# Output projection of a two-mixer layer: the mixers' parts summed in separate PSUM banks and scaled by tokens, transposes two tiles behind

**Profiler page.** How to read it: one execution, slowest core, us unless ns; L and a number is a source line. 1 busy time by engine, 2 the same in 40 slices (tenths; PEclk the granted TensorE clock), 3 DMA queues, 4 the chain that set the end, 5 groups by cost and what they waited for, 6 DMA issues and landing times.

```text
span 3231.9 us, 44319 instructions; the slowest of 8 cores (3178.3 to 3231.9 us)
## 1 busy us (share of the span) xinstructions
PE 2731.1 (85%) x14899; PEld 1310.6 (41%) x14899; DVE 1777.4 (55%) x2671; ACT 714.9 (22%) x1249; POOL 718.8 (22%) x569
## 2 busy tenths in 40 slices
PE   1416878988738799899999999998789999999994
PEld 1216534444313344444444444443334444444441
DVE  6756334667757666515445454546724554545458
ACT  1237323333325444330000101010110000010100
POOL 3725322355524322200000000001310000000004
PEclk9998989989958999999999999999989999999997
DMA  9976888899863833555555555555675555555554
GB/s 216 213 182 165 154 142 161 152 161 153 142 173 54 183 131 131 134 77 77 79 79 79 73 78 73 78 79 78 178 138 76 79 79 78 79 71 77 75 79 182
DMA packets 343352, 378.48 MB, mean 117 GB/s; under 512 B 53520, under 2 KB 285776, under 8 KB 331104
## 3 DMA queue, kind: packets, MB, share of 16 engines
q0 software_dynamic: 263024, 207.63, 48.2%
q1 hardware_dynamic: 80112, 168.02, 16.0%
HBM read 508.18 MB, written 75.04 MB: 180 GB/s over the span
## 4 chain that ended last, share of the span: by engine, by line
PE 67%; DMA 12%; DVE 7%; POOL 5%; issue 4%; ACT 2%; SPq 1%; POOLq 1%; DVEq 0%; ACTq 0%
PE PS L1736 26%; PE PS L1761 26%; DMA SB<-w_ada 4%; PE PS L1684 4%; PE PS L1030 2%; DMA SB<-w_in 2%; PE PS L1049 2%; PE PS L569 2%; PE PS L1041 2%; DMA SB<-w_ff 2%; POOL SB L437 1%; DMA SB<-rec 1%; POOL SB L1652 1%; DMA SB<-w_out 1%; DMA ys<-SB 1%
## 5 line engine op out<-in xcount | busy, mean ns | idle before, releaser
L1761 PE MATMUL PS<-SB 128*128 128x512 bf16 x4096 | 903.5, 383 | 52.2 <-DVE SB L1926 38.1
L1736 PE MATMUL PS<-SB 128*128 128x512 bf16 x4096 | 896.2, 381 | 22.9 <-DMA SB<-w_ff 18.2
L1926 DVE TENSOR_TENSOR SB<-PS,SB 128x512 f32<-128x512 f32 x960 | 655.8, 690 | 143.7 <-DVE SB L1926 108.9
L1761 PEld LDWEIGHTS PS<-SB 128*128 128x128 bf16 x4096 | 402.3, 98 | 548.3 <-issue 75.0
L1914 DVE TENSOR_TENSOR SB<-SB 128x512 bf16<-128x512 f32 x256 | 180.9, 709 | 787.1 <-ACT SB L1855 787.1
L1736 PEld LDWEIGHTS PS<-SB 128*128 128x128 bf16 x4096 | 402.3, 98 | 511.4 <-issue 33.5
L1572 POOL DMA_DIRECT2D SB<-w_ff x128 | 121.4, 948 | 1608.5 <-PE PS L1736 830.0
L1855 ACT ACTIVATE SB<-PS 128x512 f32<-128x512 f32 x256 | 152.2, 597 | 1477.4 <-PE PS L1736 1477.4
L1684 PE MATMUL PS<-SB 128*128 128x512 bf16 x1024 | 226.0, 381 | 10.1 <-DMA SB<-w_out 10.1
L429 PE MATMUL PS<-SB 128*128 128x2 bf16 x1536 | 53.3, 164 | 145.9 <-DMA SB<-w_ada 145.7
L1030 PE MATMUL PS<-SB 128*128 128x512 bf16 x512 | 127.9, 407 | 45.7 <-POOLq L289 20.0
(11 more groups left out here) (188 smaller groups left out, 2426.7 us busy)
## 6 DMA issues: line engine op xcount, KB each, us to landing
SB<-w_ff POOLq DMA_DIRECT2D x128, 1024.0 KB, 10.5
SB<-w_ada POOLq DMA_DIRECT2D x96, 512.0 KB, 13.8
SB<-xp SPq DMA_DIRECT2D x16, 1024.0 KB, 5.9
ys<-SB SPq DMA_DIRECT2D x16, 1024.0 KB, 5.5
yp<-SB SPq DMA_DIRECT2D x16, 1024.0 KB, 3.9
SB<-rec SPq DMA_DIRECT2D x32, 386.0 KB, 5.9
rec<-SB SPq DMA_DIRECT2D x16, 516.0 KB, 3.2
SB<-xs SPq DMA_DIRECT2D x8, 1024.0 KB, 30.2
```

What stands on the lines that cost most here:

```text
L1736: mm = e.matmul(PS[(G * 8 + i) % 4][:, :], lhsT=wv[:, k, (cc % 2) * 128:(cc % 2 + 1) * 128], rhs=HTU[u][k][:, th * 512:(th + 1) * 512], st ...
L1761: mm = e.matmul(PS[4 + n % 4][:, :], lhsT=AT[G % 2][:, cc, t * 128:(t + 1) * 128], rhs=wv[:, cc, (nb % 2) * 512:(nb % 2 + 1) * 512], start ...
L1926: done.inc(e.tensor_tensor(out=fsl, in0=PS[4 + n % 4][:, :], in1=fsl, op=ALU.add), ("f", G, n))
```

**Old kernel.**

| what | value |
|---|---|
| median of 3 runs (lowest, highest) | 3229.49 us (3218.99, 3381.61) |
| profiled execution, its span (slowest core) | 3233.75 us, 3231.9 us |
| TensorE matmul busy over the span | 2731.1 us (85%) |
| GLU stage, TensorE busy in 990 to 1050 us | 25.29 + 19.09 of 60 us |
| start of the GLU stage: L1377, 8 float32 matmuls 128x512 | 6.5 us |
| GLU stage: L1528, 4 reciprocals 128x512 on VectorE | 13.4 us |
| GLU stage: L1539, 32 products with the ratio on VectorE | 21.1 us |
| back stage: L1684, 1024 matmuls, first and last start | 1051.1 and 1334.7 us |
| back stage, TensorE busy in 1120 to 1335 us | 206.01 of 215 us |
| back stage, idle before L1701 (flips) until ScalarE L1790 | 19.0 us |
| first wait of the MLP: chain, DMA of w_ff from 1345.87 us | 32.51 us |

**Task.**

```python
y = y * jax.nn.sigmoid(y @ w_glu + b_glu)                      # end of the state-space mixer: y_b
mix = jnp.concatenate([rmsnorm(y_a, g_out_a), rmsnorm(y_b, g_out_b)], axis=-1) @ w_out
x = x + gate_m * rmsnorm(mix, g_post_mix)
h = rmsnorm(x, g_pre_ffn) * (1.0 + scale_f) + shift_f
f = jnp.square(jax.nn.relu(h @ w_ff1)) @ w_ff2
x = x + gate_f * rmsnorm(f, g_post_ffn)
```

**Change tried.** The chunk mixer's 8 channel blocks and the state-space mixer's 8 are summed in two PSUM banks. ScalarE takes out the second with a new scale `RB`, and VectorE adds the first times `RA`. The ratio by channels (`glu_quot`, `glu_ratio_act`, `glu_rat`) and the float32 matmuls that fed it are gone; the sums of squares of y_b are turned to tokens by 16 one-column matmuls for each unit. Three pairs of banks serve the projections and two banks the flips. `MIX` has three buffers. The flip of tile i-2 is split: groups 0 and 1 follow the second projection of tile i, groups 2 and 3 the fourth. Group 1 alone is copied out by VectorE, the others by ScalarE. The second statistics of a tile are a square with a running sum on ScalarE. The last two loads of W_out are asked for after block 18 of the GLU stage, where it was 27.

```diff
 def pool_glu(e):
-            if i == 27:
+            if i == 18:
                 e.wait_ge(ac.sem, ac["mt", 0, 7])
                 for j in (2, 3):
                     wo_load(e, j)
 def pe_glu(e):
-        for a in range(4):
-            done.inc(e.matmul(PS[4 + a][:, :], lhsT=ONESF, rhs=ACCA[a], start=True, stop=True), ("ma", a))
 def glu_total(e, u):
-            done.inc(e.matmul(PS[4 + 2 * u + th][:, :], lhsT=ONESF, rhs=ACCB[2 * u + th], start=True, stop=True), ("mb", u, th))
+            for t in range(8):
+                mm = e.matmul(PS[4 + u][64 * th:64 * th + 64, t:t + 1], lhsT=ACCB[2 * u + th][:, 64 * t:64 * t + 64], rhs=ONESF[:, 0:1],
+                              start=True, stop=True, tile_position=(0, 64 * th))
+        done.inc(mm, ("mb", u))
 def dve_glu(e):
-            if i == 17:
-                glu_quot(e, 0)
-            if 18 <= i < 26:
-                glu_rat(e, 0, i - 18)
+            if i == 22:
+                glu_recip(e, 0)
 def pe_back(e):
+        def project(i, nb):
...
+            else:
+                e.wait_ge(ac.sem, ac[("mix",) + order[n - 3]])
+                e.wait_ge(dv.sem, dv[("mix",) + order[n - 3]])
+            for k in range(16):
+                mm = e.matmul(PS[2 * (n % 3) + k // 8][:, :], lhsT=HTU[u][k][:, t * 128:(t + 1) * 128], rhs=WO[nb][:, k, :],
+                              start=(k % 8 == 0), stop=(k % 8 == 7))
...
+        def flip(i, kgs):
             e.wait_ge(ac.sem, ac["xn", i])
+            for kg in kgs:
+                if i or kg >= 2:
+                    p = i * 4 + kg - 2
+                    by = dv if p % 4 == 1 else ac
+                    e.wait_ge(by.sem, by["ht", p // 4, p % 4])
...
+        for i, nb in order:
+            project(i, nb)
+            if nb % 2 and i >= 2:
+                flip(i - 2, (nb - 1, nb))
+        flip(14, range(4))
         pe_ff1(e, 0)
+        flip(15, range(4))
 def act_back(e):
         def normed(i):
-            e.wait_ge(dv.sem, dv["ms", i])
-            act_root(e, done, c1, ("root", i))
+            e.wait_ge(po.sem, po["x1", i])
+            done.inc(e.activation(out=MIX[i % 3], in_=XT[i % 2], func=AF.Square, accum_out=smcol(c1 + 2)))
...
+                evict(i, 0)
+                evict(i, 1)
                 normed(i - 1)
+                back_ht(e, i - 2, (0,), done, pe_)
+                evict(i, 2)
+                evict(i, 3)
+            e.wait_ge(dv.sem, dv["ms0", i])
+            act_root(e, done, 80 + (i % 8) * 8, ("root0", i))
+            if i >= 2:
+                back_ht(e, i - 2, (2, 3), done, pe_)
 def dve_back(e):
+        for i in range(16):
+            for h in range(2):
+                if i >= 2 or h:
+                    mix(i, 2 * h)
+                    mix(i, 2 * h + 1)
+                mix_stat(i, 2 * h)
+                mix_stat(i, 2 * h + 1)
+                if h == 0 and i >= 1:
+                    x1_stat(i - 1)
+            dve_stat(e, done, BNS[:, t, :, :].rearrange("p a b -> p (a b)"), 4, c0, ("ms0", i))
+            e.wait_ge(ac.sem, ac["root0", i])
...
+            done.inc(e.scalar_tensor_tensor(out=MIX[i % 3], in0=MIX[i % 3], scalar=smcol(c0 + 4), in1=GM[i // 8],
+                                            op0=ALU.mult, op1=ALU.mult), ("mg", i))
+            if i >= 2:
+                back_ht(e, i - 2, (1,), done, pe_)
```

More of the change, by code:

```diff
@@ L130, in build @@
     RA = carve(A_MISC, 16)
+    RB = carve(A_MISC, 16)
     assert A_MISC + taken[A_MISC] <= 53200
@@ L180, in build @@
     SQB = [carve(A_TAIL, 512) for _ in range(2)]
-    MAE = [carve(A_TAIL, 1024) for _ in range(2)]
+    taken[A_TAIL] += 2048
     ACCB = [carve(A_TAIL, 512) for _ in range(4)]
@@ L199, in build @@
     XF = RING2
-    MIX = [RING2[1], ATV[1].bitcast(F32)]
+    MIX = [RING2[1], ATV[1].bitcast(F32), words(A_H1 + 4096, 2048)]
     GM = [ATV[0].bitcast(F32), FFP[2].bitcast(F32)]
@@ L1405, in glu_total @@
     def glu_total(e, u):
-        done, ac, po = C("glu_pe"), C("glu_act"), C("glu_pool")
+        done, po = C("glu_pe"), C("glu_pool")
         for th in range(2):
-            e.wait_ge(ac.sem, ac["mae", 2 * u + th])
             e.wait_ge(po.sem, po["acc", 16 * u + 14 + th])
-            done.inc(e.matmul(PS[4 + 2 * u + th][:, :], lhsT=ONESF, rhs=ACCB[2 * u + th], start=True, stop=True), ("mb", u, th))
+            for t in range(8):
+                mm = e.matmul(PS[4 + u][64 * th:64 * th + 64, t:t + 1], lhsT=ACCB[2 * u + th][:, 64 * t:64 * t + 64], rhs=ONESF[:, 0:1],
+                              start=True, stop=True, tile_position=(0, 64 * th))
+        done.inc(mm, ("mb", u))
     def act_glu(e):
@@ L1415, in act_glu @@
         done.inc(e.activation(out=smcol(0, 16), in_=PS[0][:, 0:16], func=AF.Sqrt, bias=EPSC, scale=1.0 / 1024.0), "rr")
[L1416 to L1424, removed]
         for o in range(1, 8, 2):
@@ L1441, in act_glu @@
                 glu_square(e, i - 1)
[L1442 to L1445, removed]
+            if 16 <= i < 20:
+                glu_mt(e, 0, 2 * i - 32)
+                glu_mt(e, 0, 2 * i - 31)
+            if i == 20:
+                glu_root(e, 0)
     def glu_square(e, i):
@@ L1458, in glu_square, with glu_root @@
             e.wait_ge(ns.sem, ns["ns"])
[L1459 to L1465, removed]
+        done.inc(e.activation(out=(SQB[i % 2] if o else ACCB[a]).rearrange("p (n j c) -> p j n c", n=8, j=4),
+                              in_=YG[u][:, o, th * 512:(th + 1) * 512].rearrange("p (j n c) -> p j n c", j=4, n=8),
+                              func=AF.Square), ("sqb", i))
+    def glu_root(e, u):
+        done, pe_ = C("glu_act"), C("glu_pe")
+        e.wait_ge(pe_.sem, pe_["mb", u])
+        done.inc(e.activation(out=smcol(16 + 8 * u, 8), in_=PS[4 + u][:, 0:8], func=AF.Sqrt, bias=EPSC, scale=1.0 / 1024.0), ("rb", u))
     def glu_mt(e, u, o):
@@ L1471, in glu_mt @@
             e.wait_ge(pe_.sem, pe_["glu", 16 * u + 15])
-        e.wait_ge(dv.sem, dv["rat", u, o])
+        e.wait_ge(dv.sem, dv["yg", 16 * u + 2 * o + 1])
         done.inc(e.activation(out=MTB[u][:, o, :].rearrange("p (n j c) -> p j n c", n=8, j=8),
@@ L1517, in glu_gate, with glu_recip @@
         done.inc(e.tensor_tensor(out=ysl, in0=ysl, in1=SIGT[i % 2], op=ALU.mult), ("yg", i))
[L1519 to L1532, removed]
-        done, ac = C("glu_dve"), C("glu_act")
[L1534 to L1539, removed]
+    def glu_recip(e, u):
+        done, ac = C("glu_dve"), C("glu_act")
+        e.wait_ge(ac.sem, ac["rb", u])
+        done.inc(e.reciprocal(out=RB[:, 8 * u:8 * u + 8], in_=smcol(16 + 8 * u, 8)), ("RB", u))
     def dve_stat(e, done, stats, nst, col, name):
@@ L1616, in sp_back @@
                     elif n == 0:
-                        e.wait_ge(pe_.sem, pe_["tr", 14, 3])
+                        e.wait_ge(pe_.sem, pe_["tr", 15, 3])
                     load_x1(e, n, t)
@@ L1651, in pool_back @@
             e.wait_ge(dv.sem, dv["mg", i])
-            done.inc(e.tensor_tensor(out=XT[i % 2][:, :], in0=XT[i % 2][:, :], in1=MIX[i % 2], op=ALU.add), ("x1", i))
+            done.inc(e.tensor_tensor(out=XT[i % 2][:, :], in0=XT[i % 2][:, :], in1=MIX[i % 3], op=ALU.add), ("x1", i))
         first = FIDX["ff1", 17, 0]
@@ L1666, in pool_fin, with mix_bank @@
         done.inc(e.tensor_tensor(out=XF[t % 2][:, :], in0=XF[t % 2][:, :], in1=MO[t], op=ALU.add), ("y", n, t))
+    order = [(0, 0), (0, 1), (1, 0), (1, 1), (0, 2), (0, 3), (1, 2), (1, 3)] + [(i, nb) for i in range(2, 16) for nb in range(4)]
+    def mix_bank(i, nb):
+        return 2 * (order.index((i, nb)) % 3)
     def pe_back(e):
         done, ac, dv = C("back_pe"), C("back_act"), C("back_dve")
-        def project(i, nbs):
+        def project(i, nb):
             u, t = i // 8, i % 8
[L1673 to L1688, removed]
@@ L1690, in flip @@
-        def flip(i):
-            e.wait_ge(ac.sem, ac["xn", i])
[L1692 to L1698, removed]
+            n = order.index((i, nb))
+            if t == 0:
+                mt = C("glu_act")
+                e.wait_ge(mt.sem, mt["mt", u, 7])
@@ new lines, in project @@
+            if i == 0:
+                ld = C("ld_wo_%d" % nb, 16)
+                e.wait_ge(ld.sem, ld["wo"])
+            if n < 3:
+                ga = C("glu_act")
+                e.wait_ge(ga.sem, ga["sig", 29 + 2 * n] if n < 2 else ga["rb", 1])
+            else:
[4 more added lines that the diff above has]
+                              start=(k % 8 == 0), stop=(k % 8 == 7))
@@ L1699, in flip @@
+            done.inc(mm, ("mix", i, nb))
+            if (i, nb) == (0, 1):
+                glu_total(e, 1)
+        def flip(i, kgs):
+            e.wait_ge(ac.sem, ac["xn", i])
+            for kg in kgs:
[3 more added lines that the diff above has]
+                    e.wait_ge(by.sem, by["ht", p // 4, p % 4])
                 for j in range(4):
                     k = kg * 4 + j
-                    tr = e.transpose(out=PS[4 + kg][:, j * 128:(j + 1) * 128], in_=MIX[i % 2][:, k * 128:(k + 1) * 128],
```

(108 more changed lines are left out.)

**Effect.** The kernel now needs 3.1% more time.

The changed kernel takes 3334.86 us (median of four executions; 3321.93 the lowest; 3325.50 the median of the three that enter the ratio). Its ratio to the kernel before is 1.0314, with a 95% interval of 1.0264 to 1.0365: slower by 3.1%. Executions in which one die was granted a lower clock (one of the four, 3744.73 us) are left out of every ratio and comparison here, and the rows of the fourth experiment are those of a core on the undisturbed die.

The account below looks back on a forecast made before the run. TensorE's new wait for VectorE's copy of group 1 was to bound each tile: 3229 - 25 (head) + 109 (13 tiles, 8.4 us more each) = 3313 us, taken as 3308; range 3265 to 3335 us, eight times in ten.

Parts of the forecast that it names:

- A new wait of 7.7 us in each tile: Back stage: TensorE stands from the fourth projection until VectorE, after the gated product, copies out group 1; tile 23.5 us.
- 1.3 us a tile for the clock: Back-stage tiles: slow clock after each idle adds 1.3 us, making 24.8 us a tile, 8.4 more than before.
- 25 us gained by the head: GLU stage and first tiles: less work and shorter early waits bring the third tile some 25 us earlier.
- 19 us were forecast for the start of the projections: Head: without the float32 matmuls and VectorE's reciprocals and products, the projection starts 19 us earlier.
- The MLP's first wait moves with the last gated product: Start of the MLP: its first wait hangs on the last gated product and shifts with it; no size of its own.
- The sum: Whole kernel: 3229 - 25 + 109 = 3313 us, taken as 3308; slower by over 2% given 0.68.
- The way to the other side, 3195 us with the wait gone: Back stage: group 1's copies fall into unseen slack, leaving only the gains; strongest way to end not slower, no separate chance.

Follow-up runs that it names:

- the fourth experiment: Changed kernel with TensorE's wait filled by 30 unused 128x512 matmuls after group 2's transposes of each tile (last wait unfilled): 3290.29 and 3307.45 us, ratio 1.0223 to the kernel before.

**Why the prediction was right in its direction and its cause, and where its sizes were off.**

**Main cause.** TensorE stands for 7.7 us in each of 14 tiles, 107.3 us in all, before the last four transposes of a tile. Their PSUM bank still holds an earlier group of the same tile's transposes, which VectorE copies out behind the gated product of a later tile; that product needs the projection TensorE has just done. With nothing but this copy moved ahead of VectorE's last two sums, a tile took 18.08 us for 25.65, and the kernel 3226.07 and 3242.03 us, about the level of the kernel before (3223.98 to 3229.94 us).

- **A new wait of 7.7 us in each tile** (take-out, sum, statistics, product and copy, one after the other): right. It measured 7.6 to 8.0 us. With the copy put directly ahead of the product the wait was 5.43 us, shorter by nearly the product's 2.35. That TensorE doesn't go on with the next projection, for which it needs nothing, is the order of its program: in the trace no matmul starts in the wait. The Trainium skill says the same on the page "TensorE: Matmul & The Clock Gate", section "Step-by-step: what each phase is for": matmuls stay in program order, and only weight loads are pulled ahead. The trace agrees; the next projection's matmuls came behind the four transposes, after 7.69 us.
- **1.3 us a tile for the clock**: right in kind, too small. Four transposes behind the wait took 1.09 us and the 32 matmuls behind them about 8.3 and 9.4 us in turn; with the wait filled by 30 matmuls, whose result nothing uses, they took 0.63 and 7.07 us, and the granted clock was 1.00. Unfilled it was 0.77 to 0.89 in the stage, so TensorE was at the lower of its two levels, 1.2 for 2.4 GHz, for a part of it. Filled, a tile took 23.4 us, close to the 23.5 that were forecast without the clock, so the clock cost 2.2 us. This is the mis-sized term of the sum: 24.8 us a tile were forecast, 25.65 measured, 11 us over 13 tiles. The Trainium skill, on the page "TensorE: Matmul & The Clock Gate", section "HAM oscillation — how this bites in real kernels", describes a loop that pays for the slow clock anew after each wait. The trace agrees, with the price above.
- **25 us gained by the head** (from the start of the GLU stage to tile 3): 21.8 us measured. The GLU stage became 16.5 us shorter (99.7 to 83.2 us to the first projection), where 19 us were forecast for the start of the projections; in the profiled executions that start also came 19.1 us earlier, 2.6 of them because the core came to the stage earlier. The wait for W_out is gone, but the first tiles have waits of their own: 4.57 us before a projection for VectorE's sum, 3.52 us before a flip (a tile's transposes) for ScalarE, and the first of the 14 waits for group 1's copy, 7.67 us. The forecast counted 13 such waits, all behind the head.
- **The MLP's first wait moves with the last gated product**: not quite. Behind the last of the 14 waits TensorE had four more groups to transpose one by one, 6.4 us to the first matmul of the MLP, which the sum left out. And TensorE no longer waited for the MLP's weights behind its first matmuls, where on the slowest core it had waited 10.33 us: that stretch took 41.1 us before, 33.1 after. This gain hangs on the core: on three of the eight cores before there was no such wait.
- **The sum**: 109 lost less 25 gained were forecast, 84 us and so 3313 us, of which 5 were taken off without a reason. The spans of the two profiled executions differ by 88.5 us. That this is so near is in part luck: the tiles from tile 3 on cost 124.5 us and the head gave 21.8, together 18.7 us worse than the 109 and 25 that were forecast, while 14.2 us were won where no step looked for them: 8.0 at the MLP's first wait, 2.6 ahead of the GLU stage and 3.6 in the rest. The median, 3334.86 us, lies only just under the upper end of the range, 3335.
- **The way to the other side, 3195 us with the wait gone**: that kernel exists. With the copies of group 0 and group 1 both ahead of the normalisation and the last sums, a tile took 16.65 us and the kernel 3199.04 us, 0.9% under the kernel before. The forecast left out what stands between: with group 1's copy alone moved, the loop through ScalarE, VectorE and GpSimd takes 18.08 us a tile, because ScalarE copies group 0 between the normalisation and the next take-outs. Then the head's gain is used up and the time is about that of the kernel before.

So separate banks for the two mixers' parts don't make the matmuls dearer by themselves: filled, the changed kernel ran 32 projection matmuls in 7.07 us, and before the change 64 took 13.98. The loss is in the order of the copies that empty the two banks left for the flips.

**What to carry to other kernels.**

When banks are taken from one use for another, follow each copy that empties a bank in the program of its engine, and ask what stands in front of it: a copy of 1.4 us behind a chain that needs the waiting engine's latest result turned into 7.7 us of standing in each tile. Price such a wait with the clock that it costs, which here was 2.2 us beside the 7.7; and where a stage has a second loop close behind (18.08 us here), work that out before counting on the whole wait.

**What was not expected of the hardware.**

A shorter wait left more of the slow clock to the matmuls. After 7.7 us of standing the next 32 matmuls took about 8.3 and 9.4 us in turn, for 7.07 at the full clock; after 5.43 us they took 9.1 to 9.4 us each time from the second tile on. So of the 2.2 us by which the mean wait fell only 1.85 us came off the tile (25.65 to 23.80 us; on all eight cores it lay at 25.5 to 25.7 and at 23.75 to 24.0 us). After waits of 2.2 to 2.6 us they took 7.07 us in some tiles and 8.4 to 8.8 us in others. The granted clock was no lower for the shorter wait (0.81 to 0.89 in stretches of 30 us, for 0.77 to 0.89), so it seems that more of the slow time fell on work and less on the wait; no run tests this. Why the same wait costs something in one tile and nothing in the next, no run here shows.
